# A decoder trunk on one core: RWKV's output product by seven half products, with weight sums on GpSimd

## The edit

The two token blocks of a pair (0 and 1, then 2 and 3) and the two halves of k make a 2x2 problem against the 2x2 halves of `w_o`, and seven half products with sums of halves take the place of eight (14 products of four k steps instead of 8 of eight k steps). GpSimd makes four differences of weight halves (each 128x2048 elements) ahead of and behind its work for the head norm; VectorE makes four sums of token halves per pair (128x512 each) and adds the fourteen results to `h`; three of the sums lie in `g`'s rows of blocks 0 to 2, which are used up. Transposes turn over three banks. The load of expert 0's `w2` waits for product P7 of the second pair, as two of the weight sums lie in its room. Removed lines of `rwkv_out_phase` are left out here; they stand in the listing above.

```diff
     def load(self, sp):
+        self.load_w13(sp)
+        self.load_w2(sp)
+    def load_w13(self, sp):
         for j in range(4):
             sp.dma_start(self.room13[:, 1, 2 * j:2 * j + 2], self.w13[0, j]).then_inc(self.s_w13[j], 16)
+    def load_w2(self, sp):
         for j in range(2):
             sp.dma_start(self.room2[:, 1, 2 * j:2 * j + 2], self.w2[0, j]).then_inc(self.s_w2[j], 16)
...
+def rwkv_out_phase(t, a, y, v, g, lnw, lnb, sq, mt, ring, s_w, keep, first, sums):
...
+    ORDER = (("P1", 0), ("P2", 0), ("P5", 0), ("P1", 1), ("P3", 0), ("P6", 0), ("P2", 1), ("P7", 0), ("P5", 1), ("P4", 0), ("P3", 1), ("P6", 1),
+             ("P7", 1), ("P4", 1))
+    GOES_TO = {"P1": (0, 0), "P2": (0, 0), "P3": (0, 1), "P6": (0, 1), "P5": (1, 1), "P7": (1, 1), "P4": (1, 0)}
+    A_BANK, C_BANK, B_BANK, TURNED = (4, 7), (6, 3), 5, (0, 1, 2)
+    made = {step: i + 1 for i, step in enumerate(ORDER)}
+    part = {f"{i + 1}{j + 1}": ring[j][:, i * HK:(i + 1) * HK, :] for i in range(2) for j in range(2)}
+    right = {"P1": part["11"], "P2": part["21"], "P3": part["22"], "P5": part["12"], "P6": sums[0], "P7": sums[1], "P4": sums[2]}
+    spare = g.rearrange("p m (h k n) -> p m h k n", h=2, k=HK)
+    def left(half):
+        low, high = mt[:, 0:HK, :], mt[:, HK:KD, :]
+        even, odd = (slice((2 * half + i) * P, (2 * half + i + 1) * P) for i in range(2))
+        return {"P1": low[:, :, even], "P2": high[:, :, even], "P5": low[:, :, odd], "P4": high[:, :, odd],
+                "P7": spare[:, 0, half], "P6": spare[:, 1, half], "P3": spare[:, 2, half]}
+    def bank_of(prod, half):
+        return t.bank[B_BANK if prod == "P2" else (C_BANK if prod in ("P5", "P3") else A_BANK)[half]]
     with ExitStack() as c:
         sem = lambda n: t.semaphore(f"out_{n}")
+        s_tr, s_ev, s_pe, s_add, s_t, s_left = (sem(n) for n in ("transposed", "evacuated", "product", "added", "weight_sums", "token_sums"))
         normed = HeadNorm(t, c, "out", y, v, g, lnw, lnb, sq, keep)
+        norm = ffn_norm(t, c, 1, [(0, 1), (2, C_BANK[1]), (A_BANK[0], C_BANK[0]), (0, 1)], (None, None, None, 0))
         block = c.enter_context(nc.Block())
         @block.sync
         def _(sp):
             sp.wait_ge(normed.s_y, 1)
+            first.load_w13(sp)
+            norm.store(sp, 1, range(LAST))
+            sp.wait_ge(s_pe, made[("P7", 1)])
+            first.load_w2(sp)
+            norm.store(sp, 1, range(LAST, NT))
         @block.gpsimd
         def _(pool):
+            for half in range(2):
+                pool.wait_ge(s_w[half], 16)
+            nc.gpsimd.tensor_tensor(part["12"], part["12"], part["11"], ALU.subtract).then_inc(s_t, 1)
             normed.squares(pool, LAST)
+            pool.wait_ge(s_t, 1)
+            nc.gpsimd.tensor_tensor(sums[0], part["22"], part["12"], ALU.subtract).then_inc(s_t, 1)
+            pool.wait_ge(s_t, 2)
+            nc.gpsimd.tensor_tensor(sums[1], sums[0], part["11"], ALU.subtract).then_inc(s_t, 1)
+            nc.gpsimd.tensor_tensor(sums[2], part["21"], sums[0], ALU.subtract).then_inc(s_t, 1)
         @block.tensor
         def _(pe):
             def transposes(m):
                 if m == LAST:
                     pe.wait_ge(normed.s_y, 1)
                 for i in range(2):
+                    n = 2 * m + i
+                    if n >= len(TURNED):
+                        pe.wait_ge(s_ev, n - len(TURNED) + 1)
                     for j in range(4):
+                        mm = nc.tensor.transpose(t.bank[TURNED[n % len(TURNED)]][:, j * P:(j + 1) * P], y[:, m, (4 * i + j) * P:(4 * i + j + 1) * P], t.ident)
                     mm.then_inc(s_tr, 1)
+            def product(prod, half):
+                begins = prod in ("P1", "P5", "P2")
+                if prod == "P1":
+                    pe.wait_ge(s_ev, 4 * half + 2)
+                    pe.wait_ge(s_w[0], 16)
+                if prod == "P3":
+                    pe.wait_ge(s_w[1], 16)
+                if prod in ("P5", "P6", "P7", "P4"):
+                    pe.wait_ge(s_t, {"P5": 1, "P6": 2, "P7": 3, "P4": 4}[prod])
+                if prod in ("P5", "P3"):
+                    pe.wait_ge(s_left, 4 * half + (2 if prod == "P5" else 4))
+                if prod in ("P3", "P6", "P7", "P4"):
+                    pe.wait_ge(s_add, made[({"P3": "P5", "P6": "P1", "P7": "P6", "P4": "P7"}[prod], half)])
+                if (prod, half) == ("P2", 1):
+                    pe.wait_ge(s_add, made[("P2", 0)])
+                u, w = left(half)[prod], right[prod]
+                for kk in range(HK):
+                    mm = nc.tensor.matmul(bank_of(prod, half)[:, :], u[:, kk, :], w[:, kk, :], start=begins and kk == 0, stop=kk == HK - 1,
+                                          skip_group_check=not begins)
+                mm.then_inc(s_pe, 1)
             transposes(0)
             transposes(1)
+            for prod, half in ORDER:
+                product(prod, half)
+                if (prod, half) == ("P1", 0):
+                    transposes(2)
+                if (prod, half) == ("P3", 0):
+                    transposes(LAST)
+                if (prod, half) == ("P6", 1):
+                    pe.wait_ge(s_ev, 2 * NT)
+                    norm.transposes(pe, 0)
+                if (prod, half) == ("P7", 1):
+                    norm.transposes(pe, 1)
+            norm.transposes(pe, 2)
...
         def _(act):
             def evacuate(m):
                 for i in range(2):
+                    n = 2 * m + i
+                    act.wait_ge(s_tr, n + 1)
                     nc.scalar.activation(mt[:, 4 * i:4 * i + 4, m * P:(m + 1) * P],
+                                         t.bank[TURNED[n % len(TURNED)]][:, :].rearrange("p (k n) -> p k n", k=4), ACT.Copy).then_inc(s_ev, 1)
             evacuate(0)
             evacuate(1)
             normed.deviation(act, LAST)
+            evacuate(2)
+            evacuate(LAST)
+            for m in range(LAST):
                 norm.root(act, m)
                 norm.scale(act, m)
+            norm.squares(act, LAST, s_add, len(ORDER))
             norm.root_of_sum(act, LAST)
             norm.copy_parts(act, 0, LAST)
             norm.copy_parts(act, LAST, NT)
         @block.vector
         def _(dve):
+            def token_sums(half):
+                u = left(half)
+                dve.wait_ge(s_ev, 4 * half + 4)
+                nc.vector.tensor_tensor(u["P7"], u["P1"], u["P5"], ALU.subtract).then_inc(s_left, 1)
+                dve.wait_ge(s_left, 4 * half + 1)
+                nc.vector.tensor_tensor(u["P5"], u["P5"], u["P4"], ALU.add).then_inc(s_left, 1)
+                dve.wait_ge(s_left, 4 * half + 2)
+                nc.vector.tensor_tensor(u["P6"], u["P5"], u["P1"], ALU.subtract).then_inc(s_left, 1)
+                dve.wait_ge(s_left, 4 * half + 3)
+                nc.vector.tensor_tensor(u["P3"], u["P2"], u["P6"], ALU.subtract).then_inc(s_left, 1)
+            def add(*steps):
+                for prod, half in steps:
+                    i, j = GOES_TO[prod]
+                    dve.wait_ge(s_pe, made[(prod, half)])
+                    earlier = {"P2": "P1", "P6": "P3", "P7": "P5"}.get(prod)
+                    if earlier is not None:
+                        dve.wait_ge(s_add, made[(earlier, half)])
+                    hs = t.h[:, 2 * half + i, j * HALF:(j + 1) * HALF]
+                    nc.vector.tensor_tensor(hs, hs, bank_of(prod, half)[:, :], ALU.add).then_inc(s_add, 1)
+            def square(m, last):
+                dve.wait_ge(s_add, made[last])
+                norm.mean_square(dve, m)
+                norm.inverse(dve, m)
             nc.vector.memset(t.padded, -3e38)
             normed.start(dve)
+            normed.sums(LAST)
+            normed.centre(LAST)
+            token_sums(0)
+            normed.variance(LAST)
+            normed.scale(LAST)
+            add(("P1", 0))
+            normed.weigh(LAST)
+            add(("P2", 0))
+            normed.shift(LAST)
+            add(("P5", 0))
+            normed.bonus(LAST)
+            normed.gate(LAST)
+            add(("P1", 1), ("P3", 0))
+            token_sums(1)
+            add(("P6", 0))
+            square(0, ("P6", 0))
+            add(("P2", 1), ("P7", 0), ("P5", 1), ("P4", 0))
+            square(1, ("P4", 0))
+            add(("P3", 1), ("P6", 1))
+            square(2, ("P6", 1))
+            norm.evacuate(dve, 0)
+            add(("P7", 1))
+            norm.evacuate(dve, 1)
+            add(("P4", 1))
+            norm.evacuate(dve, 2)
             norm.evacuate(dve, LAST)
             norm.inverse(dve, LAST)
             norm.scale_on_vector(dve, LAST)
...
     wo_ring = [t.ring[1], M["ag"]]
     rwkv_scan_phase(t, a, M["sigma"], M["ag"], M["r"], M["k"], V["v"], V["g"], btok, ktok, u, state, keep, wo_ring, s_w)
     first = FirstExpert(t, a, 1)
+    sums = views(t, RING + 3 * KD * SEQ, [("t2", (HK, HALF)), ("t3", (HK, HALF))])
```

(22 more changed lines are left out.)

8 lines of the change are left out of this document (removed).

## What the kernel has to compute

```python
y = ((y - mean) * lax.rsqrt(var + RWKV_LN_EPS)).reshape(Bsz, S, D) * lnx_w + lnx_b
bonus = jnp.sum(r_h * k_h * r_k, axis=-1, keepdims=True) * v_h
y = y + bonus.reshape(Bsz, S, D)
return (y * g).astype(u.dtype) @ w_o          # 512x1024 @ 1024x1024
```

## Baseline

| | us |
|---|---|
| median of three runs (1524.13 to 1526.57) | 1525.05 |
| the profiled execution, its own time | 1524.18 |
| its span, first to last instruction | 1522.4 |
| TensorE (PE) busy | 1439.0 (95%) |
| VectorE (DVE) busy | 686.2 (45%) |
| ScalarE (ACT) busy | 407.6 (27%) |
| GpSimd (POOL) busy | 338.9 (22%) |
| mean granted TensorE clock | 0.981 of full speed |

### Profiler output for the unedited kernel

One profiled execution on the slowest core, in us unless ns is written; L12 is line 12 of the kernel. 1 busy time (PEld: TensorE's weight loads), 2 busy tenths in 40 slices (PEclk: granted clock), 3 DMA queues, 4 the chain that ended last, 5 costly groups with the idle time before them and its releaser, 6 DMA issues. The chain is left out here.

```text
span 1522.4 us, 26935 instructions
## 1 busy us (share of the span) xinstructions
PE 1439.0 (95%) x10988; PEld 795.9 (52%) x10988; DVE 686.2 (45%) x1332; ACT 407.6 (27%) x768; POOL 338.9 (22%) x219
## 2 busy tenths in 40 slices
PE   6999999989999999999889999989998999999896
PEld 3764444566446434333476444479996463333333
DVE  4457400148337612213484663708567264321136
ACT  2212023274102112111262694143232111211112
POOL 1134421566431100110213043011131011010002
PEclk9999999999999999999989999979999999999998
DMA  6243334030152999999733012000011449999995
GB/s 235 86 163 113 117 129 138 0 111 1 56 221 99 408 416 419 416 419 420 271 150 108 3 56 77 8 2 2 29 57 57 194 182 397 419 419 418 420 419 220
DMA packets 71045, 299.78 MB, mean 197 GB/s; under 512 B 7980, under 2 KB 9900, under 8 KB 46000
## 3 DMA queue, kind: packets, MB, share of 16 engines
q1 hardware_dynamic: 60976, 275.88, 46.2%
q0 software_dynamic: 5216, 14.65, 2.7%
q10 hardware_dynamic: 4768, 8.05, 1.4%
HBM read 275.51 MB, written 25.95 MB: 198 GB/s over the span
## 5 line engine op out<-in xcount | busy, mean ns | idle before, releaser
L1760 PE MATMUL bank<-arena 128*32 128x512 f32 x2048 | 232.0, 593 | 17.9 <-DMA arena<-in_moe_w 17.9
L699 PE MATMUL bank<-arena 128*128 128x512 f32 x384 | 167.4, 592 | 0.0
L2080 DVE TENSOR_TENSOR arena<-arena,bank 64x512 f32<-64x512 f32 x32 | 22.1, 691 | 297.9 <-ACT arena L1849 297.7
L1760 PEld LDWEIGHTS bank<-arena 128*32 128x32 f32 x2048 | 64.4, 110 | 149.6 <-issue 114.8
L2254 PE MATMUL bank<-arena 128*128 128x512 f32 (+1 forms) x304 | 133.2, 604 | 0.7 <-ACT arena L2389 0.7
L2119 POOL DMA_INDIRECT arena<-token_rows,index x42 | 42.6, 1014 | 353.8 <-DVE index L1935 309.1
L1787 PE MATMUL bank<-arena 128*32 128x512 f32 x1024 | 116.5, 595 | 0.0
L699 PEld LDWEIGHTS bank<-arena 128*128 128x128 f32 x384 | 71.9, 190 | 84.7 <-issue 84.4
L1222 PE MATMUL bank<-arena 128*128 128x512 f32 x224 | 98.4, 594 | 1.0 <-DVE h L1317 0.5
L2254 PEld LDWEIGHTS bank<-arena 128*128 128x128 f32 (+1 forms) x304 | 54.1, 189 | 60.0 <-issue 54.7
L1849 ACT ACTIVATE arena<-bank 64x512 f32<-64x512 f32 x32 | 18.8, 588 | 220.3 <-PE bank L1760 220.3
(11 more groups left out here) (472 smaller groups left out, 2392.2 us busy)
## 6 DMA issues: line engine op xcount, KB each, us to landing
arena<-in_moe_w SPq DMA_DIRECT2D x192, 1024.0 KB, 19.7
arena<-in_w_in_e SPq DMA_DIRECT2D x22, 1024.0 KB, 5.3
slot_rows<-common SPq DMA_DIRECT2D x20, 512.0 KB, 8.5
arena<-in_w_out_e SPq DMA_DIRECT2D x8, 1024.0 KB, 5.3
slot_rows<-arena ACTq DMA_DIRECT2D x56, 128.0 KB, 8.7
token_rows<-arena SPq DMA_DIRECT2D x8, 512.0 KB, 2.6
arena<-in_rw_wr SPq DMA_DIRECT2D x2, 2048.0 KB, 10.5
arena<-in_rw_wk SPq DMA_DIRECT2D x2, 2048.0 KB, 8.0
```

The costliest lines, as they stand in the source:

```text
L699: mm = nc.tensor.matmul(bank[:, :], u[:, kk, half * P:(half + 1) * P], w[:, kk, :], start=begins and kk == 0, stop=kk == HK - 1, skip_grou ...
L1760: mm = nc.tensor.matmul(bank[H[s]][band * BAND:(band + 1) * BAND, :], xt[:, kk, half, s * BAND:(s + 1) * BAND], b["w13"][:, e, k, w * FF:( ...
L2080: nc.vector.tensor_tensor(u, b["silu"][PAIR:P, s, :], bank[H[s]][PAIR:P, :], ALU.mult).then_inc(s_u, 1)
```

## Measured

Slower: a run takes 0.65% more time than it did.

The changed kernel takes 1535.1 us (median of four runs, 1534.55 to 1536.08), against 1525.63 us for the kernel before in the same runs (now the median of four): ratio 1.0065, 95% interval [1.0053, 1.0077]. It is 9.5 us slower; the forecast was 1534.2 in a range of 1528 to 1539. The profiled execution took 1535.63 us with a span of 1533.8, in which the difference to the profile of before is a little larger, 11.4 us.

A forecast was written before the change was run, and what follows sets the result against it. TensorE, busy 95% of the span, was taken as the bound. Products ending at 1221.0, plus 13.5 us of waits and 2.3 of clock, gave 1236.8, 9.1 us later: 1533.3 us profiled, 1534.2 median, range 1528 to 1539.

The forecast's parts named there:

- Products removed: TensorE's output products: 112 instructions in place of 128, saving 6.9 us, or 6.7 with two new waits near the end.
- Turns: VectorE's operations with two SBUF inputs and GpSimd's SBUF reads exclude each other for whole instructions; 13.5 us of TensorE lost.
- Where it begins: Phase opening: VectorE's `centre` starts at 1169.0 and takes about 4 us; 1.22 us would refute the forecast at once.
- The two waits of TensorE: TensorE idles 5.9 us for ScalarE's copy of block 2, then from about 1192 to 1197.3 for P5's add.
- The clock: TensorE's granted clock falls to 0.50 behind the idle stretch, costing 2.3 us at P3, bounds 0 and 3.4.
- Edits at nothing: Token sums beyond turns, extra adds on VectorE, and later loads of `w13` and `w2` were put at no cost.
- The total: End of the phase's products: 1236.8 against 1227.74 before, 9.1 us later.
- One for one: After the phase: a shift of its end moves the last stage's stream and the kernel's end by the same amount.
- (a): Rival, phase opening: GpSimd and VectorE don't get in each other's way; sum -6.7 us, 1518.3; chance 7%.
- (b): Rival, TensorE behind its waits: the clock doesn't fall or its fall is hidden; +6.8 us, 1531.9; chance 18%.
- (c): Rival: GpSimd isn't interrupted between operations where it has no semaphore to wait for; +10.7 us, 1535.8; chance 13%.
- (d): Rival: turns, but VectorE gets through sooner, so the added wait eats just the gain; 1522 to 1528; chance 7%.

The follow-up runs named there:

- e1: Changed kernel with GpSimd's four weight differences left out, constants written without a read in their places; 1518.6 us, ratio 0.995.
- e2: Changed kernel with each weight difference replaced by GpSimd writes of about the same length that read nothing; 1519.84 us, ratio 0.9957.
- e5: Kernel before with GpSimd's four weight differences added, written to a scratch that nobody reads; 1526.91 us, ratio 1.0007.
- e8: Changed kernel with each GpSimd weight difference split into four instructions of 128x512, same work and order; 1525.17 us, ratio 0.9993.
- e3: Changed kernel with ScalarE copying block 2 ahead of the deviation; 1534.46 us, ratio 1.0052.
- e9: Changed kernel with eight unused products ahead of TensorE's first wait and seventeen ahead of its second; 1531.97 us, ratio 1.0037.
- e6: Kernel before with only the load of expert 0's w2 moved behind the last block's first half product; 1526.41 us, ratio 0.9999.
- e7: Changed kernel with TensorE, ScalarE and GpSimd work reordered so GpSimd's long reads and VectorE's two-input operations hardly meet; 1522.05 us, ratio 0.9975.
- e4: Changed kernel with eight small unused products ahead of each of TensorE's two waits; 1534.14 us, ratio 1.0047.

## Afterwards

### Why the prediction was right, point by point

- *Products removed, 6.9 us.* Right: with the contention away (e1, e2) the stretch is 6.5 us shorter than before, against 6.7 by the prediction's sum with its two new waits near the end (58.5 to 51.8). Each of these waits shows 0.16 us in e1.
- *Turns.* Right, and shown from several sides: away with the reads (e1, e2), kept in another kernel (e5), cut in four (e8). Single operations: token sums of 2.27, 2.27 and 4.87 us were forecast as 2.4, 2.4 and 5, the differences' end near 1194 was 1193.98.
- *Where it begins.* Here the prediction was wrong in the detail. It said that `centre` (its line L2646, L2652 in the changed kernel) would take about 4 us, and that 1.22 us there "would refute me at once". It took 1.23. Taken by its letter that sign came true. The hold-up lay one instruction earlier, in a step that I left out of the sum: `centre`'s small tensor_scalar was itself caught, 3.20 us in place of 0.17. The Trainium skill counts a tensor_scalar among the operations that can contend (SBUF — State Buffer, "Who interferes with whom"); the trace agrees. So `centre` ended at 1174.05 and not at 1173.1, of which 0.7 is the later opening of the phase in this profile, and everything behind it waited as forecast. The sign should have named the end of `centre`, not the length of one of its steps.
- *The two waits of TensorE.* In place, ahead of the fourth product (P1 of the second pair) and the fifth (P3), which the prediction's list of signs miscounts as fifth and sixth: ScalarE's copy behind the deviation, then P5's add behind `shift`. The first was 3.89 us and not 5.9, because the products began at 1171.4 and not at 1169.2. e3 shows that this one doesn't count by itself, as the walk had it.
- *The clock.* Forecast at 2.3 us, measured at 1.9 (e9's stretch) and 2.1 (P3's 5.57 us in place of 3.43).
- *Edits at nothing.* w2's later load: e6 shows nothing lost, within 0.1%. For the second pair's token sums and the six adds the traces show no wait of TensorE behind them; they weren't tried alone.
- *The total.* The stretch was forecast to end at 1236.8, 67.6 us long; it ended at 1237.35, 65.9 us long. The products began 2.2 us later than forecast and ended 0.55 later. Of the 2.2 us, 0.8 are the later opening of the phase and 1.4 the opening transposes, 3.25 us in place of 1.81. These aren't the change's doing: they take 3.1 to 3.4 us in all ten experiments, and with nothing changed on TensorE the late-w2 kernel (e6) shows the clock at 0.57 and 0.58 there, where the profile of before has 1.00. In the changed kernel TensorE's first wait swallowed the delay, since VectorE's chain sets the end. That the end came within 0.55 us of the forecast is in part luck: the phase opened 0.8 us late, and from there VectorE's chain to the add of P5 took 0.4 us less than the walk had it. By the interval the kernel is 8.1 to 11.7 us slower, so that the medians agree with the forecast's 9.1 to 0.4 us says no more than that.
- *One for one.* Nearly: the stretch ended 9.6 us later, the span 11.4; the medians differ by 9.5. From the end of the stretch to the first product with `w2` 44.1 us passed before (1227.74 to 1271.83) and 45.6 in the changed kernel (1237.35 to 1282.96). Most of the rest arises there, in the routing, where the clock was low for longer. In the ten experiments, none of which edits this part, the same way takes 44.1 to 45.6 us, so one profile of each can't assign this to the change. The windows, before, then after:

```profile
1236.00:1240.00 4.00, 3.95 (x15) 0.65 0.01 4
1240.00:1244.00 4.00, 4.00 (x23) 0.92 0.61 203
```

```profile
1244.00:1248.00 4.00, 2.75 (x12) 0.79 0.08 31
1248.00:1252.00 4.00, 4.00 (x11) 0.50 0.16 29
1252.00:1256.00 4.00, 4.00 (x24) 0.86 0.95 393
```

- *Rivals.* (a) needed `centre` to end by 1170.3 and the later steps to keep their durations; `centre` ended at 1174.05, and `scale` and `weigh` took three and four times as long. e1 and e2 come near that rival's 1518.3 (1518.6 and 1519.8) once the reads are away, so its price was about right and its condition false. (b) and (c) fall: the clock fell (with it held, in e9, the kernel is 5.7 us slower than before, against (b)'s 6.8), and VectorE got its turn between GpSimd's operations even where GpSimd had no semaphore to wait for (token sum 2 took 2.27 us, not over 6). (d) falls too: the add of P5 ended at 1197.64, not earlier than the forecast 1197.3.

### What to carry to other kernels

An engine with idle time isn't a free engine: before moving elementwise work to GpSimd, list which of VectorE's operations in that time read two inputs from SBUF, and count up to one whole GpSimd instruction for each; a tensor_scalar from SBUF to SBUF belongs on the list too. If they must meet, cut GpSimd's instructions short (some 10 us here for the same work); better, let them meet where nobody waits for VectorE (e7), since e5 shows that the same contention costs next to nothing there. And follow the order of each in-order engine to the one operation that others wait for: here an add of 0.69 us behind six caught operations.

### What the runs showed of the hardware that I had not expected

- A tensor_scalar of 128x16, SBUF to SBUF, looks to be held up by GpSimd even where that only writes: in e2 it takes 0.45 us in place of 0.17 and ends when the first write of 128x2048 does, while the two-input tensor_tensor behind it isn't held up by the second. This is a single instance. Beside a reading difference it takes 3.2 us in the changed kernel, in e3 and in e5.
- The granted clock can fall after the wait is over: in e4 it fell about 0.7 us behind the restart that followed a 4.00 us gap, and P3 took 5.21 us (1198.74 to 1203.95) in place of 3.43, though the clock still showed 1.00 when the wait ended.
